# Two norms taken as one, the last two expert pairs interleaved, and three modulation blocks by rows per projection

### What is the reference?

```python
def _rmsnorm(x, g):
    y = x * rsqrt(mean(x * x, axis=-1) + EPS)
    return y * g

# first block: retention, conv FFN, stick-breaking attention, conv FFN, then
x = _rmsnorm(x, final_norm)
# second block
mod = silu(c) @ w_ada + b_ada                  # 6 vectors of 1024: shift1, scale1, gate1, shift2, scale2, gate2
hn = rms_norm(x, g_norm1) * (1 + scale1) + shift1
proj = hn @ w_in                               # q, k, v, o, 8 gate columns, q_a, k_a, v_a
x = x + gate1 * (mix(proj) @ w_out)
hn2 = rms_norm(x, g_norm2) * (1 + scale2) + shift2
# router: the best of 4 groups, two of its 8 experts; every expert: (silu(h @ w_gate) * (h @ w_up)) @ w_down
x = x + gate2 * hierarchical_moe(hn2, ...)     # 32 experts, hidden width 512
return rms_norm(x, g_final)
```

### What does the change do?

The two norms are computed from one pass: x times the row `final_norm` is made beside the squares of x, the squares of both are summed, one square root gives both factors, and the second factor is put into a diagonal matrix that takes the place of the identity in the transposes. Eviction and split go tile by tile, and the first half of `mix_in` waits for one tile at a time; the gate products stand behind it, in four groups of 32 columns with a sum after them. In the expert stage gate and up of pair 15 are loaded and multiplied before the downs of pair 14, whose tiles come in halves as those of pair 15 do; the hidden values, the weights and the selection of pair 15 have buffers of their own; the loop has 2 trips and four pairs are written out. The first half of the downs of pair 1 is asked for when half of the first gate product is done, and the load of the other half waits for the whole. The last norm multiplies by the row vector before the root is known, and ScalarE and VectorE share the scaling. Of the 12 modulation blocks three, not two, are taken by rows beside the projection `ret_out`, and three, not four, beside the first `down`; the buffer `gates`, free early, is the first of the two to be filled and read. The diff, cut to its core:

```diff
--- before.py
+++ after.py
...
@@ -354,16 +356,43 @@
...
+        def two_norms_act(act):
+
             nc.scalar.activation(credit[:, 7:8], const[:, 0:1], ACT.Sqrt)
             for t in range(NT):
-                act.wait_ge(s, whole if t else whole - tile)
-                nc.scalar.activation(xn[:, t, :], x[:, t, :], ACT.Square,
+                act.wait_ge(x_new, update(3) - 2 + 2 * t)
+                nc.scalar.activation(norm_squares[:, 2 * t, :], x[:, t, :], ACT.Square,
                                      accum_out=stat[:, t:t + 1]).then_inc(norm_ss, 1)
-            act.wait_ge(norm_ms, r + 1)
-            nc.scalar.activation(stat[:, 4:6], stat[:, 2:4], ACT.Sqrt).then_inc(norm_sd, 1)
+                act.wait_ge(norm_ms, LATE + t + 1)
+                nc.scalar.activation(norm_squares[:, 2 * t + 1, :], xn[:, t, :], ACT.Square,
+                                     accum_out=stat[:, 32 + t:33 + t]).then_inc(norm_ss, 1)
+            act.wait_ge(norm_ms, LATE + NT + 1)
+            nc.scalar.activation(stat[:, 40:44], stat[:, 36:40], ACT.Sqrt).then_inc(norm_sd, 2)
+
+        def two_norms_rows(dve, t):
+
+            dve.wait_ge(row_in, 16)
+            dve.wait_ge(x_new, update(3) - 2 + 2 * t)
+            nc.vector.tensor_tensor(xn[:, t, :], x[:, t, :], rowv[:, :], ALU.mult).then_inc(norm_ms, 1)
+
+        def two_norms_dve(dve, link):
+
+            dve.wait_ge(norm_ss, NT * LATE + 3)
+            nc.vector.tensor_scalar(stat[:, 36:38], stat[:, 0:2], 1.0 / D, EPS, ALU.mult, ALU.add)
+            link(nc.vector.tensor_scalar(stat[:, 34:36], stat[:, 0:2], EPS / D, EPS * EPS, ALU.mult, ALU.add))
+            dve.wait_ge(norm_ss, NT * LATE + 4)
+            nc.vector.scalar_tensor_tensor(out=stat[:, 38:40], in0=stat[:, 32:34], scalar=1.0 / D, in1=stat[:, 34:36],
+                                           op0=ALU.mult, op1=ALU.add).then_inc(norm_ms, 1)
+            dve.wait_ge(norm_sd, LATE + 2)
+            link(nc.vector.reciprocal(stat[:, 44:48], stat[:, 40:44]))
+            for t in range(NT):
+                last = nc.vector.tensor_scalar(norm_diag[:, t, :], ident, stat[:, 46 + t:47 + t], None, ALU.mult)
+            last.then_inc(norm_xn, NT)
+
+        def two_norms_rest(act):
+
+            for t in range(NT):
+                nc.scalar.activation(x[:, t, :], xn[:, t, :], ACT.Identity, scale=stat[:, 44 + t:45 + t]).then_inc(x_new, 1)
...
@@ -386,16 +415,15 @@
...
-            n = N_TR[r]
-            idle_turns(turns)
-            pe.wait_ge(norm_xn, LATE + NT * (n - LATE + 1))
+        def two_norms_pe(pe):
+
+            idle_turns(6)
+            pe.wait_ge(norm_xn, LATE + NT)
             for j in range(4):
                 for k in (2 * j, 2 * j + 1):
                     for t in range(NT):
-                        last = nc.tensor.transpose(ps[:, j, (k % 2) * T + t * P:(k % 2) * T + (t + 1) * P],
-                                                   xn[:, t, k * P:(k + 1) * P], ident)
+                        last = nc.tensor.matmul(ps[:, j, (k % 2) * T + t * P:(k % 2) * T + (t + 1) * P],
+                                                xn[:, t, k * P:(k + 1) * P], norm_diag[:, t, :], start=True, stop=True)
                 last.then_inc(norm_tr, 1)
 
...
@@ -678,10 +708,10 @@
...
         us = carve(16448, 2, C)
-        ada_w = [carve(6656, 4, C), gates[:, :, :].rearrange("p a (b n) -> p (a b) n", n=C)]
+        ada_w = [gates[:, :, :].rearrange("p a (b n) -> p (a b) n", n=C), carve(6656, 4, C)]
...
-        ADA_ROWS, ADA_PE = 2, 6
+        ADA_ROWS, ADA_PE = 3, 6
...
@@ -794,6 +830,7 @@
...
+        LAST = {88: 90, 89: 91, 90: 92, 91: 93, 92: 88, 93: 89}
...
@@ -875,15 +921,25 @@
...
-                N = TILES * (r + 1) - 2
+            def two_halves(N, first):
                 for e in range(2):
                     s, value, _ = used(N + e - NS)
                     sp.wait_ge(s, value)
                     dst, src, _ = expert_tile(N + e)
+                    sp.dma_start(dst[:, 0:2, :], src[:, 0:2, :]).then_inc(first[e], 16)
+                for e in range(2):
+                    dst, src, done = expert_tile(N + e)
+                    sp.dma_start(dst[:, 2:4, :], src[:, 2:4, :]).then_inc(done, 16)
+
+            def first_downs():
+                sp.wait_ge(m_half, 1)
+                for e in range(2):
+                    dst, src, _ = expert_tile(NS + e)
                     sp.dma_start(dst[:, 0:2, :], src[:, 0:2, :]).then_inc(half_in[e], 16)
                 for e in range(2):
-                    dst, src, done = expert_tile(N + e)
+                    s, value, _ = used(e)
+                    sp.wait_ge(s, value)
+                    dst, src, done = expert_tile(NS + e)
                     sp.dma_start(dst[:, 2:4, :], src[:, 2:4, :]).then_inc(done, 16)
...
-                for n in range(first + 6 * TURN * trips, TILES - 2):
-                    expert_load(TILES * r + n)
-                last_downs(r)
-
-            expert_pass(0, NS)
+                        expert_load(first + m, i)
+                for n in range(first + 6 * TURN * trips, TILES * (r + 1) - 4):
+                    expert_load(n)
+                two_halves(TILES * (r + 1) - 4, (next_half, next_half))
+                two_halves(TILES * (r + 1) - 2, half_in)
+
+            first_downs()
+            expert_pass(0)
             sp.wait_ge(t_flag, 1)
             most = sp.value_load(flag[0:1, 0:1])
...
+                    expert_pass(r)
+            for done, value, t, half in ((f_sd, NT + 1, 0, 0), (f_sd, NT + 2, 0, 1), (out_ready, 1, 1, 1), (out_ready, 2, 1, 0)):
+                cols = slice(half * C, (half + 1) * C)
+                sp.wait_ge(done, value)
+                sp.dma_start(out[0].rearrange("(t p) d -> p t d", p=P)[:, t, cols], xn[:, t, cols]).then_inc(out_done, 16)
...
@@ -945,9 +1004,9 @@
                 pool.dma_start(ada_w[kh], w_ada[:, 4 * kh:4 * kh + 4, nb * C:(nb + 1) * C]).then_inc(ada_in[kh], 16)
 
             pool.wait_ge(wide_mm, 2)
+            ada_load(0, 0)
+            pool.wait_ge(r_t, 2 * RH)
             ada_load(0, 1)
-            pool.wait_ge(r_t, 2 * RH)
-            ada_load(0, 0)
             for place in range(1, NB):
...
@@ -1219,19 +1280,31 @@
...
 
-            norm_pe(pe, 5, 10)
-            nc.tensor.matmul(ps[:, 7, 0:NR], ones, shift_sum, start=True, stop=True).then_inc(t_lg, 1)
-            normed_whole(pe, 5)
-            pe.wait_ge(mix_small, 64)
-            for k in range(KD):
-                last = nc.tensor.matmul(ps[0:2 * LH, 4, 0:T], w8[:, k, :], hT[:, k, :], start=(k == 0), stop=(k == KD - 1))
-            last.then_inc(mi_g, 1)
-            normed(pe, 5)
+            two_norms_pe(pe)
+
+            def gate_products():
+                nc.tensor.matmul(ps[:, 7, 0:NR], ones, shift_sum, start=True, stop=True).then_inc(t_lg, 1)
+                normed_whole(pe, 5)
+                pe.wait_ge(mix_small, 64)
+                for kh in range(2):
+                    for j in range(4):
+                        last = nc.tensor.matmul(ps[32 * j:32 * (j + 1), 4, 0:T], w8[:, 4 * kh + j, :], hT[:, 4 * kh + j, :],
+                                                start=(kh == 0), stop=(kh == 1))
+                last.then_inc(mi_g, 1)
+
+            def gate_sum():
+                pe.wait_ge(l_i, 1)
+                nc.tensor.matmul(ps[0:2 * LH, 5, T:2 * T], sel8, gate_parts, start=True, stop=True).then_inc(mi_g, 1)
+
+            def forget_rows():
+                pe.wait_ge(l_i, 2)
+                nc.tensor.matmul(ps[0:LH, 5, 0:T], ident[0:2 * LH, LH:2 * LH], rows4[0:2 * LH, 0, :], start=True, stop=True)\
+                    .then_inc(mi_f, 1)
 
             def by_feature_half(h, bank, middle=None):
                 buf = split_ready(pe, "mix_in", h)
                 if middle is None:
-                    by_feature(bank, buf).then_inc(wide_mm, 1)
+                    by_feature(bank, buf, 5 if h == 0 else None).then_inc(wide_mm, 1)
                 else:
                     by_feature(bank, buf, None, (0,))
...
@@ -1331,11 +1404,12 @@
...
             by_feature_half(0, 0)
-            pe.wait_ge(l_i, 1)
-            nc.tensor.matmul(ps[0:LH, 5, 0:T], ident[0:2 * LH, LH:2 * LH], rows4[0:2 * LH, 0, :], start=True, stop=True)\
-                .then_inc(mi_f, 1)
-            for h in range(1, 4):
-                by_feature_half(h, h)
+            gate_products()
+            by_feature_half(1, 1)
+            gate_sum()
+            by_feature_half(2, 2)
+            forget_rows()
+            by_feature_half(3, 3)
 
...
@@ -1509,48 +1584,88 @@
...
+
+            def last_pairs(j):
+                gate_or_up(j, 1)
+                gather(j + 1, 0)
+                turn_hidden(j)
+                gather(j + 1, 1)
+                gate_or_up(j + 1, 0)
+
+                pe.wait_ge(m_hc, j + 1)
+                pe.wait_ge(m_sw, j + 2)
+                for t in range(NT):
```

(160 more changed lines are left out.)

222 lines of the change are left out of this document (117 added, 105 removed).

### What did one profiled run look like?

How to read it: one execution, slowest core, us unless ns; L and a number is a source line. 1 busy time by engine, 2 the same in 40 slices (tenths; PEclk the granted TensorE clock), 3 DMA queues, 4 the chain that set the end, 5 groups by cost and what they waited for, 6 DMA issues and landing times.

```text
span 1374.6 us, 19509 instructions
## 1 busy us (share of the span) xinstructions
PE 1330.6 (97%) x7924; PEld 979.6 (71%) x7924; DVE 768.7 (56%) x1357; ACT 559.5 (41%) x851; POOL 33.3 (2%) x54
## 2 busy tenths in 40 slices
PE   8999899999998999999999999999999999999996
PEld 8988578999786898899988787864544454445442
DVE  5754567878787544698875777852222222223222
ACT  4444645555554377565554654641111111111111
POOL 2000000000001000000000000000000000000000
PEclk9999999999999999999999999999999999999998
DMA  9557256778865553255655463389999999999994
GB/s 346 187 196 265 101 171 202 264 241 282 305 247 199 171 180 123 71 185 183 244 189 185 167 241 126 123 367 385 428 429 426 429 428 429 428 428 428 429 428 190
DMA packets 112724, 372.73 MB, mean 271 GB/s; under 512 B 4476, under 2 KB 64156, under 8 KB 99984
## 3 DMA queue, kind: packets, MB, share of 16 engines
q1 hardware_dynamic: 104784, 344.07, 65.0%
q0 software_dynamic: 7872, 27.76, 5.9%
HBM read 370.75 MB, written 1.05 MB: 270 GB/s over the span
## 4 chain that ended last, share of the span: by engine, by line
PE 81%; DMA 8%; DVE 7%; ACT 3%; issue 1%; DVEq 0%; SPq 0%; ACTq 0%
PE ps L1470 13%; PE ps L632 13%; PE ps L594 8%; PE ps L595 8%; PE ps L596 8%; PE ps L1491 7%; PE ps L1452 4%; PE ps L609 3%; PE ps L611 3%; PE ps L610 3%; DMA ring<-in_w_expert_up_dram 3%; DMA arena<-in_w_expert_up_dram 3%; DVE w_low L531 2%; PE ps L1497 2%; DMA ring<-in_ret_w_in_dram 1%
## 5 line engine op out<-in xcount | busy, mean ns | idle before, releaser
L531 DVE TENSOR_TENSOR w_low<-ring,w_high 128x1024 fp32r<-128x1024 f32 x264 | 311.4, 1221 | 128.2 <-ACT w_high L523 127.9
L523 ACT ACTIVATE w_high<-ring 128x1024 fp32r<-128x1024 f32 x264 | 264.9, 1052 | 204.4 <-PE ps L632 89.9
L594 PE MATMUL ps<-h_high,w_high 128*128 128x256 f32 x1088 | 311.6, 286 | 4.2 <-DVE w_low L531 2.7
L595 PE MATMUL ps<-h_low,w_high 128*128 128x256 f32 x1088 | 307.7, 283 | 0.0
L596 PE MATMUL ps<-h_high,w_low 128*128 128x256 f32 x1088 | 307.6, 283 | 0.0
L594 PEld LDWEIGHTS ps<-h_high,w_high 128*128 128x128 f32 x1088 | 208.4, 192 | 15.7 <-issue 7.2
L595 PEld LDWEIGHTS ps<-h_low,w_high 128*128 128x128 f32 x1088 | 208.6, 192 | 0.0
L596 PEld LDWEIGHTS ps<-h_high,w_low 128*128 128x128 f32 x1088 | 208.5, 192 | 0.0
L1470 PE MATMUL ps<-ring,arena 128*64 128x512 f32 x608 | 176.6, 594 | 2.1 <-DMA arena<-in_w_expert_gate_dram 1.2
L1470 PEld LDWEIGHTS ps<-ring,arena 128*64 128x64 f32 x608 | 57.4, 137 | 110.6 <-issue 110.6
L632 PE MATMUL ps<-w_high,h_high 128*128 128x512 f32 x304 | 95.5, 395 | 4.5 <-DVE h_low L547 3.6
(11 more groups left out here) (362 smaller groups left out, 1674.6 us busy)
## 6 DMA issues: line engine op xcount, KB each, us to landing
ring<-in_ffn_w_up_dram SPq DMA_DIRECT2D x44, 1024.0 KB, 7.7
ring<-in_w_expert_up_dram SPq DMA_DIRECT2D x20, 2048.0 KB, 22.3
ring<-in_w_expert_down_dram SPq DMA_DIRECT2D x18, 2048.0 KB, 26.0
ring<-in_w_expert_gate_dram SPq DMA_DIRECT2D x18, 2048.0 KB, 23.7
ring<-in_ret_w_in_dram SPq DMA_DIRECT2D x11, 2048.0 KB, 8.1
arena<-in_w_expert_gate_dram SPq DMA_DIRECT2D x11, 2048.0 KB, 27.4
ring<-in_ffn_w_down_dram SPq DMA_DIRECT2D x10, 2048.0 KB, 9.0
arena<-in_w_expert_down_dram SPq DMA_DIRECT2D x9, 2048.0 KB, 23.6
```

The lines of the kernel that those rows point to most:

```text
L523: nc.scalar.activation(hi, raw, ACT.Copy).then_inc(hi_done, 1)
L531: last = eng.tensor_tensor(lo, raw, hi.bitcast(F32), ALU.subtract)
L594: nc.tensor.matmul(o, hi, hTh[:, k, :], start=(k == 0), stop=False)
L595: nc.tensor.matmul(o, hi, hTl[:, k, :], start=False, stop=False)
```

### How long did it take before?

| what | value |
|---|---|
| median of 3 runs | 1377.75 us (1376.3 to 1378.11) |
| profiled execution: time, span | 1376.63 us, 1374.6 us |
| granted TensorE clock, mean over the span | 0.992 |
| busy: TensorE, VectorE, ScalarE | 1330.6, 768.7, 559.5 us |
| DMA rate in seven stretches of 50 us from 950 to 1300 us | 428 to 429 GB/s, share 1.00 to 1.01 |
| DMA rate, 1300 to 1350 us; 1350 to 1375 us | 426; 97 GB/s |
| bytes moved, mean rate | 372.73 MB, 271 GB/s |

### What did the forecast say?

The prediction saw TensorE waiting for chains, not its own work, in three stretches, with queues and TensorE nearly full in the expert stage. Gains of 5.5 + 1 + 3.5 + 1.5 + 0.5 = 12 us gave 1365.75 us, range 1361 to 1371.

### What happened to the run time?

| | before | after |
|---|---|---|
| median | 1377.83 us (1376.3 to 1378.11, 4 runs) | 1362.32 us (1361.3 to 1364.01, 4 runs) |
| profiled execution, span | 1374.6 us | 1359.5 us |
| busy: TensorE, VectorE, ScalarE | 1330.6, 768.7, 559.5 us | 1324.6, 768.2, 569.6 us |

A forecast was written before the change was run, and what follows sets the result against it.

The forecast's parts named there:

- The modulation rows: Output and down projections: one more VectorE block beside one, one fewer beside another, about even, 0.5 us gained.
- The two norms taken as one: Norms ahead of `mix_in`: transposes about 3.5 us forward, gate products moved behind the first half; 5.5 us gained, all on the path.
- The expert stage: Queues full at 428 GB/s, TensorE almost as full; 1 us gained at its start and 3.5 us at its end.
- earlier half loads: Expert stage's start, 385 GB/s with about 3.5 us of missing transfer: perhaps 1 us recovered.
- the last two pairs interleaved: Expert stage's end: gate and up of pair 15 ahead of four megabytes of downs fill TensorE's waits; 3.5 us.
- the last landing: Expert stage's end: the last weights land, and TensorE's remaining work ends, about 3.5 us earlier than before.
- The last norm: Kernel's end: two products taking 1.41 us on VectorE behind the root, half prepared and shared between engines, save 1.5 us.
- The feared other side: First output projection, third conv group: VectorE falls behind, unrolled pairs cost code fetches; 1381 us, chance of slower 0.03.

### Why was the prediction right in its time and wrong in the largest term of the gain?

The forecast was 1366 us with a range of 1361 to 1371, a gain of about 12 us; 1362.32 us were measured, a gain of 15.5. The direction and the range held. But the sum held by luck: one term was far too small (0.5 us forecast, 6.9 us measured alone), and the terms for the expert stage and the last norm (6 us together) were far too large (2.3 us measured alone).

- *The modulation rows: one more block of them on VectorE beside one projection and one fewer beside another, "about even, 0.5 us gained".* This step failed, and it is the main cause of the measured outcome. With this part alone in the kernel before, the time fell from 1377.01 to 1370.08 us, 6.9 us. What ended TensorE's idle time behind the first down projection, 6.05 us, was the residual on VectorE; ahead of it in VectorE's queue stood the second half of a fourth modulation block, which waited 4.30 us for a 1 MB load and then took 3.11 us. Leaving out the load and its wait, with all the work kept, took 4.38 us off TensorE's idle time; leaving out the work, with the wait kept, took 2.96 us off it (6.05 to 3.09). The block moved to the earlier projection costs little there: between profiles with about the same granted clock there, the first modulation product began 0.2 to 1.3 us later with the third block than without. VectorE had room: from 170 to 180 us it was busy for 5.27 us before and 8.50 us after, and the buffer that is now read first had been asked for at 26 us. That the order of the buffers is what keeps the price low was not tested by itself. In the trace of before, the idle time was the longest single wait of TensorE in the kernel. I saw it in the list and took it for a later projection's, since the list of waits gives no time; so I balanced VectorE's work over the two projections and never asked which wait ends last.
- *The two norms taken as one, the split by tiles and the gate products moved back: 5.5 us.* Right: alone they gave 5.0 us, by the medians and by the distance from the last transposes ahead of the second FFN to the first gather (351.5 to 346.4 us). The transposes came 3.45 us sooner, as forecast (3.5), the first product 6.30 us sooner, and part of that goes back into the gate products, moved and not removed, and the slower first half.
- *The expert stage: 1 us at its start from earlier half loads, and 3.5 us at its end from the last two pairs interleaved.* Too large. Alone, together with the last norm, it gave 2.3 us, and the stage from first gather to last scatter fell from 446.3 to 444.6 us (444.9 with the whole change). The early half loads did fill a hole: in the 10 us from 920 us before, the stream ran at 272 GB/s, and at 374 GB/s at the same distance from the first gather after. 20 us later it gave half of this back, 382 in place of 433 GB/s. Over the first 40 us the mean rose from 377 to 388 GB/s, which is about 1 us of stream gained (an estimate: 11 GB/s for 40 us, at 428 GB/s), as forecast. It did not last: in the 102 us from 340 us behind the first gather the mean was 393 in place of 396 GB/s, and the stream ended as far behind the first gather as before, or 1 us further. The failed step is the last landing, which I had counted 3.5 us earlier; only the work behind it shrank. Which slots held the late tiles back is open. How well 1.4 us can be told from chance is open too: the kernel with one dummy root ahead of the last norm, with the same instructions in this stage, took 446.8 us for it in its one profile, with one wait of 3.01 us for a tile, and five profiles with the stage as before took 446.0 to 446.8 us.
- *The last norm, half prepared and shared by two engines: 1.5 us.* It gave 0.3 us. From the end of the last scatter to VectorE's last product it is 5.2 us in place of 7.0, so the arithmetic is 1.8 us shorter. But before, the four stores were issued from 1369.3 to 1372.1 us, and the last one was alone, 2.5 us from VectorE's last product to the end; after, all four were issued between 1355.0 and 1356.5 us, most of their 1 MB moved in two windows of 1 us at 383 and 389 GB/s, and it is 4.0 us from VectorE's last product to the end. So the gain went into the stores that follow; this is read from the two traces and not isolated.
- *1.9 us that belong to no part.* The kernel before and the one with the norms alone have the same code up to 236 us, and yet in their profiled executions the first modulation product began at 236.3 us in the kernel before and at 234.4 us with the norms alone. The granted clock in the stretch from 170 to 180 us was 0.66 in the first and 1.00 in the second. The whole change's profile has 1.00 there and the profile of before 0.66, so the 1.1 us by which the two spans differ in the first stretch are 1.9 us of clock less 0.8 us for the third block.
- *The feared other side,* VectorE behind in the first output projection or with the gate rows, and code to be fetched for the pairs written out, did not show: the third block cost 0.2 to 1.3 us, the stretch with the gate rows kept its whole 5.0 us, and the two queues that load instructions moved 1.00 MB in place of 0.90.

### What carries over to other kernels?

When an engine's queue is filled with background work between the pieces that others wait for, look at the last piece of background work ahead of a hand-over, and at when its data land: its wait and its duration both come on top, even if the engine's average load has room. Ask the list of waits for its longest entry and find the time of that entry before costing anything else. And in a stage that runs at its stream's rate, as the expert stage here, count what is left to do after the last byte: that is what the reordering shortened, and not the stream.

### What did the runs show that I had not expected?

- The idle time costs more than itself, and not in proportion to its length. Windows of 10 us around the idle time before, the same place after, and the same with VectorE's last four modulation steps left out of the kernel before (length, busy times by engine, clock, DMA share, GB/s):

```profile
430.00:440.00 10.00, 5.22 (x22) 4.22 (x23) 8.32 (x15) 3.93 (x10) 3.20 (x6) 0.66 0.36 107
```

```profile
422.00:432.00 10.00, 10.00 (x50) 7.56 (x49) 7.01 (x12) 7.69 (x15) 0.00 (x0) 1.00 0.31 105
```

```profile
430.00:440.00 10.00, 7.98 (x27) 5.93 (x28) 8.43 (x16) 6.70 (x13) 2.58 (x5) 0.66 0.35 107
```

In the kernel before TensorE was idle from 428.7 to 434.8 us; the granted clock was 1.00 up to 430.5 us, 0.50 (the level of 1.2 GHz) from 431 to 437.5 us and 1.00 again from 438 us, and the 16 transposes took 3.39 us. With 1.67 us of idle the clock stayed at 1.00 and they took 2.45 us, with none 2.20. So 0.9 to 1.2 us of the 7.3 are the clock's. But with 3.09 us of idle (the last steps left out) the clock was 0.50 from 431.5 to 438 us, nearly all of it while TensorE worked: from the start of these transposes to the last ones ahead of the second FFN it took 133.7 us, against 132.1 us in the kernel before and 131.0 us with the block moved. The shorter idle time cost more clock than the longer one.

- The clock differs between executions of the same code. From 170 to 180 us, in the kernel before and with the norms alone:

```profile
170.00:180.00 10.00, 7.17 (x27) 5.58 (x26) 5.27 (x9) 3.23 (x7) 0.76 (x1) 0.66 0.71 271
```

```profile
170.00:180.00 10.00, 7.14 (x36) 5.62 (x36) 5.31 (x10) 3.36 (x7) 0.76 (x1) 1.00 0.73 284
```

In the 10 us ahead TensorE was busy for 7.46 us in both. The low clock, 0.50 from 172 to 178 us in the kernel before, is worth the 1.9 us.

- Two loads of function tables stand in the last norm of the kernel after, ahead of the squares and ahead of the roots. The Trainium skill, "ScalarE: Activation LUTs", section "What ACT_TABLE_LOAD costs", puts a switch of tables at 1283 ns for the load and 1380 ns more for a drain. The loads here agree with the first, 1.28 us each; the second doesn't show: before the root at 1353.81 us the load began 0.02 us after the last read of the squares and the root 0.01 us after the load.
